# Sample states for the q products: cast by POOL-issued transfers into sixteen own buffers

## What was changed

The 16 states for `s_inter` get 16 bf16 buffers of their own: 15 in the weights' staging buffer (free once all weights are cast) and one in `SUB[2]`. POOL issues one transfer for each state, which reads float32 and writes bf16, eight at position 5 and eight at position 6. The casts on ScalarE and POOL and SyncE's loads 0 to 15 are gone. Since the buffers 0 to 4 lie where the masked values `VM` and `KM[2]` are written at position 7, VectorE waits for the fifth state product before it writes them; the first loads for the update wait for the state products whose buffers they overwrite. The descriptor scratch stays at `dynamic_dma_scratch_size=1024`.

```diff
@@ -187,7 +187,7 @@
             return {n: st.enter_context(nc.semaphore(eng + "_" + n)) for n in names.split()}
 
         pe_s = sems("pe", "xt z_su z_sv z_sg z_q z_k z_v z_rg qkt qt7 sc u o sgu mxt out x1t gate ple si so su7 tout tple tx1 tgate")
-        act_s = sems("act", "sq xta wa vb sv su sg g2 qk qk7 sbf mx dump x1 th s0a so tsq tx1a tth")
+        act_s = sems("act", "sq xta wa vb sv su sg g2 qk qk7 sbf mx dump x1 th so tsq tx1a tth")
         dve_s = sems("dve", "ident xtd wd rotq rotk st6 mv svn vx sc S gst gmv ot mixa d x1 x1b th y vm km s1 b40h b40f b40 wsT wsTs td tx1 tx1b tg ty")
         pool_s = sems("pool", "mhalf ms rstd rms e2 dd qr kr vh ve rs sgm g2 mixb gve grs ms2 rstd2 pt xt e40 s0p vx7 tms")
         d_stg = [st.enter_context(nc.semaphore("d_stg%d" % i)) for i in range(NSTG)]
@@ -195,6 +195,7 @@
         d_rp = [st.enter_context(nc.semaphore("d_rp%d" % i)) for i in range(NSLOT)]
         d_y = [st.enter_context(nc.semaphore("d_y%d" % i)) for i in range(NSLOT)]
         d_st = [st.enter_context(nc.semaphore("d_st%d" % i)) for i in range(5)]
+        d_sb = [st.enter_context(nc.semaphore("d_sb%d" % i)) for i in range(4)]
         d_ss = [st.enter_context(nc.semaphore("d_ss%d" % i)) for i in range(5)]
         d_c = sems("dma", "ld_ident ld_cf ld_gT ld_gln ld_ggn ld_gpost ld_p st_v st_sp st_yt0 st_yt1")
 
@@ -211,7 +212,9 @@
         stg = [stage[:, i * 1024:(i + 1) * 1024] for i in range(4)] + [xst[:], BA[0][:], BA[1][:]]
         stb = stage[:].bitcast(BF16)
         S0f = [stage[:, i * 512:(i + 1) * 512] for i in range(3)] + [SUB[2][:], SUB[3][:]]
-        S0b = [stb[:, 3072 + i * 512:3584 + i * 512] for i in range(4)]
+        S0B_AT = [11, 12, 13, 14, 15, 2, 3, 4, 5, None, 0, 1, 6, 7, 8, 9]
+        S0b = [SUB[2][:].bitcast(BF16)[:, 0:512] if j is None else stb[:, j * 512:(j + 1) * 512] for j in S0B_AT]
+        S0F_SI = {16: 7, 17: 9, 18: 10, 20: 12}
         KRS = stb[:, 5120:5632]
         VM = stb[:, 5632:7680].rearrange("p (b h n) -> p b h n", b=4, h=4)
         KM = [QR[2][:], QR[3][:], stb[:, 7680:8192], KRS]
@@ -377,21 +380,14 @@
 
             def state_load(f):
                 i = f % 5
-                if f == 0:
-                    e.wait_ge(wd, 37)
-                    e.wait_ge(wa, 37)
-                if f == 3:
+                if f in S0F_SI:
+                    e.wait_ge(pe_s["si"], S0F_SI[f])
+                if f == 19:
                     e.wait_ge(dve_s["mixa"], 4)
-                if 5 <= f < 21:
-                    b = f - 5
-                    e.wait_ge(act_s["s0a"] if b % 2 == 0 else pool_s["s0p"], b // 2 + 1)
                 if f >= 21:
                     e.wait_ge(d_ss[i], 16 * len([b for b in range(f - 20) if (16 + b) % 5 == i]))
-                if f < 16:
-                    src = st_in[f].rearrange("h d e -> d h e")
-                else:
-                    gi, h = (f - 16) // 4, f % 4
-                    src = st_in[4 * gi:4 * gi + 4, h].rearrange("b d e -> d b e")
+                gi, h = (f - 16) // 4, f % 4
+                src = st_in[4 * gi:4 * gi + 4, h].rearrange("b d e -> d b e")
                 e.dma_start(out=h4(S0f[i]), in_=src).then_inc(d_st[i], 16)
 
             def state_store(b):
@@ -470,19 +466,13 @@
                     rope_load(pos + 3)
                 if pos + 1 < NPOS:
                     p_load(pos + 1)
-                if pos == SPOS - 1:
-                    for f in range(5):
-                        state_load(f)
-                if pos == SPOS:
-                    for f in range(5, 9):
-                        state_load(f)
                 if pos > SPOS:
                     for b in range(3 * (pos - SPOS - 1), min(16, 3 * (pos - SPOS - 1) + 1)):
                         state_store(b)
                 if pos > 5:
                     y_store(u - 1)
                 if pos == SPOS:
-                    for f in range(9, 20):
+                    for f in range(16, 20):
                         state_load(f)
                 if pos > SPOS:
                     b0 = 3 * (pos - SPOS - 1)
@@ -658,10 +648,10 @@
                 if b == 0:
                     e.wait_ge(dve_s["ot"], SPOS)
                     e.wait_ge(act_s["qk7"], 1)
-                e.wait_ge(act_s["s0a"] if b % 2 == 0 else pool_s["s0p"], b // 2 + 1)
+                e.wait_ge(d_sb[b // 4], 64)
                 o4 = h4(gb(4))
                 for h in range(4):
-                    r = e.matmul(out=o4[:, h, 8 * b:8 * b + 8], lhsT=S0b[b % 4][:, h * 128:(h + 1) * 128], rhs=QK[sl(SPOS)][:, h, 8 * b:8 * b + 8],
+                    r = e.matmul(out=o4[:, h, 8 * b:8 * b + 8], lhsT=S0b[b][:, h * 128:(h + 1) * 128], rhs=QK[sl(SPOS)][:, h, 8 * b:8 * b + 8],
                                  start=(b == 0 and h == 0), stop=False)
                 r.then_inc(pe_s["si"], 1)
 
@@ -1025,13 +1015,6 @@
                 e.wait_ge(pe_s["gate"], pos + 1)
                 e.activation(out=bth(pos)[:], in_=GG[:, og(pos) * 512:(og(pos) + 2) * 512], func=AF.Tanh, scale=0.5).then_inc(act_s["th"], 1)
 
-            def s0(b):
-                f = b
-                e.wait_ge(d_st[f % 5], 16 * (f // 5 + 1))
-                if b >= 4:
-                    e.wait_ge(pe_s["si"], b - 3)
-                e.activation(out=S0b[b % 4], in_=S0f[f % 5], func=AF.Copy).then_inc(act_s["s0a"], 1)
-
             def so():
                 e.wait_ge(pe_s["so"], 1)
                 e.wait_ge(pool_s["mixb"], SPOS)
@@ -1126,32 +1109,18 @@
             sg(4)
             sq(5)
             sbf(4)
-            inter = list(range(0, 16, 2))
             for pos in range(5, NPOS):
                 u = pos - 1
                 if pos > 5:
                     th(u - 1)
                 if pos == SPOS:
                     q7()
-                    s0(inter.pop(0))
                 mx(u)
-                if pos == SPOS:
-                    s0(inter.pop(0))
                 vb(pos)
-                if pos == SPOS:
-                    s0(inter.pop(0))
-                    s0(inter.pop(0))
                 qk(pos)
                 dump(u)
-                if pos == SPOS:
-                    s0(inter.pop(0))
-                    s0(inter.pop(0))
                 sv(pos)
-                if pos == SPOS:
-                    s0(inter.pop(0))
                 su(pos)
-                if pos == SPOS:
-                    s0(inter.pop(0))
                 g2(pos)
                 if pos == SPOS:
                     so()
@@ -1344,7 +1313,7 @@
 
             def s1(b):
                 i = (16 + b) % 5
-                e.wait_ge(d_st[i], 16 * ((16 + b) // 5 + 1))
+                e.wait_ge(d_st[i], 16 * ((16 + b) // 5 - (2 if i else 3)))
                 e.wait_ge(pe_s["su7"], b + 1)
                 e.scalar_tensor_tensor(out=S0f[i], in0=S0f[i], scalar=float(GAM[b % 4] ** 8), in1=gb(4), op0=ALU.mult, op1=ALU.add).then_inc(dve_s["s1"], 1)
 
@@ -1503,8 +1472,7 @@
                 if pos > 5:
                     yadd(u - 1)
                 if pos == SPOS:
-                    e.wait_ge(wd, 37)
-                    e.wait_ge(act_s["wa"], 37)
+                    e.wait_ge(pe_s["si"], 5)
                     e.wait_ge(pool_s["vh"], SPOS + 1)
                     for bb in range(4):
                         m = e.tensor_scalar(out=VM[:, bb], in0=h4(VH[SPOS % 2][:]), scalar1=cfs("bm4")[:, bb:bb + 1], scalar2=None, op0=ALU.mult)
@@ -1634,10 +1602,12 @@
                 e.tensor_tensor(out=rstd2(pos), in0=ms2(pos), in1=mhalf[:, 0:1], op=ALU.pow).then_inc(pool_s["rstd2"], 1)
 
             def s0(b):
-                e.wait_ge(d_st[b % 5], 16 * (b // 5 + 1))
-                if b >= 4:
-                    e.wait_ge(pe_s["si"], b - 3)
-                e.tensor_copy(out=S0b[b % 4], in_=S0f[b % 5]).then_inc(pool_s["s0p"], 1)
+                if b == 0:
+                    e.wait_ge(dve_s["wd"], 37)
+                    e.wait_ge(act_s["wa"], 37)
+                if b == 9:
+                    e.wait_ge(dve_s["mixa"], 3)
+                e.dma_start(out=h4(S0b[b]), in_=st_in[b].rearrange("h d e -> d h e")).then_inc(d_sb[b // 4], 16)
 
             e.memset(mhalf[:], -0.5).then_inc(pool_s["mhalf"], 1)
             e.wait_ge(pool_s["mhalf"], 1)
@@ -1707,31 +1677,31 @@
             chain(5)
             gnr(4)
             pt(5)
+            states = list(range(16))
+
+            def s0s(pos, n):
+                if pos in (SPOS - 2, SPOS - 1):
+                    for _ in range(n):
+                        s0(states.pop(0))
+
             for pos in range(5, NPOS):
                 u = pos - 1
                 qr(pos)
                 mixb(u)
-                if pos == SPOS:
-                    s0(1)
+                s0s(pos, 1)
                 kr(pos)
-                if pos == SPOS:
-                    s0(3)
+                s0s(pos, 1)
                 vh(pos)
-                if pos == SPOS:
-                    s0(5)
-                    s0(7)
+                s0s(pos, 2)
                 if pos + 2 < NPOS:
```

(9 more changed lines are left out.)

## What the kernel has to compute

```python
h = rms_norm(x, norm_pre)
z = h @ w_in                      # 1024 -> 3584: su, sv, sg, q, k, v, rg
a_out = silu(sg) * spatial_gating(gelu(su), gelu(sv), ...)
q, k = rotary(rq, pos), rotary(rk, pos) * RET_DK ** -0.5
# retention, per sequence and head, state s0 of 128 x 128
#   sample tile: o_inter = (q @ s0) * w_q ; s_final = g_chunk * s0 + k^T v
o, s_final = retention(q, k, rv, s0)
b_out = silu(rg) * group_norm(o)
x = x + rms_norm(concat(a_out, b_out) @ w_out, norm_post)
x = x + sigmoid(x @ w_ple_gate) * (p @ w_ple_proj)
```

## Baseline

| what | value |
|---|---|
| time before, median of 3 runs | 484.22 us (481.29 to 485.01) |
| the profiled execution, its own time | 481.27 us |
| its span on the slowest core (core 1) | 479.5 us |
| spans of the eight cores | 470.2 to 479.5 us |
| TensorE matmul, busy | 423.7 us (88%) |
| VectorE, ScalarE, POOL, busy | 295.6, 240.2, 244.8 us (62%, 50%, 51%) |
| chain that ended last | TensorE 65%, DMA 11%, issue 6%, ScalarE 5%, VectorE 4%, POOL 4% |
| moved by DMA | 69.31 MB, mean 145 GB/s |
| 24 us around position 7 (212 to 236 us), TensorE busy | 18.69 us, granted clock 0.93 |
| 24 us before and after it, TensorE busy | 22.95 and 24.00 us |
| state loads, 256 KB each, issue to landing | median 5.2 us |

### Profiler output for the unedited kernel

One profiled execution on the slowest core, in us unless ns is written; L12 is line 12 of the kernel. 1 busy time (PEld: TensorE's weight loads), 2 busy tenths in 40 slices (PEclk: granted clock), 3 DMA queues, 4 the chain that ended last, 5 costly groups with the idle time before them and its releaser, 6 DMA issues.

```text
span 479.5 us, 8611 instructions; the slowest of 8 cores (470.2 to 479.5 us)
## 1 busy us (share of the span) xinstructions
PE 423.7 (88%) x2517; PEld 207.3 (43%) x2517; DVE 295.6 (62%) x600; ACT 240.2 (50%) x319; POOL 244.8 (51%) x322
## 2 busy tenths in 40 slices
PE   2888797589799699998799999999999999999874
PEld 1433353145344254544445454545444445454431
DVE  1486676468554737474476868596867657474744
ACT  3546564267316345555536464636373737364521
POOL 1294244662144837466554747474747474645410
PEclk9999898799999989998899999999999999999999
DMA  7999950998254560416817171717151320201011
GB/s 196 312 292 309 301 199 2 264 347 287 82 164 150 155 176 1 154 35 190 252 43 247 48 248 39 252 36 251 37 197 38 130 73 28 89 0 45 23 45 44
DMA packets 49328, 69.31 MB, mean 145 GB/s; under 512 B 3124, under 2 KB 32860, under 8 KB 49284
## 3 DMA queue, kind: packets, MB, share of 16 engines
q1 hardware_dynamic: 49284, 68.77, 45.3%
HBM read 55.13 MB, written 13.63 MB: 143 GB/s over the span
## 4 chain that ended last, share of the span: by engine, by line
PE 65%; DMA 11%; issue 6%; ACT 5%; DVE 4%; POOL 4%; SPq 4%; ACTq 0%; DVEq 0%; POOLq 0%
PE ps_z L544 32%; PE ps_g L630 12%; PE ps_g L645 8%; DMA s_stage<-w_in 5%; PE ps_g L654 2%; DMA s_stage<-st 2%; SPq L344 2%; DMA s_stage<-w_out 1%; PE ps_t L636 1%; PE ps_g L612 1%; DMA s_x<-x 1%; PE ps_g L610 1%; PE ps_t L619 1%; PE ps_z L907 1%; PE ps_g L917 1%
## 5 line engine op out<-in xcount | busy, mean ns | idle before, releaser
L544 PE MATMUL ps_z<-s_win,s_xt 128*128 128x512 bf16 x952 | 231.6, 391 | 18.1 <-ACT s_win L938 6.1
L544 PEld LDWEIGHTS ps_z<-s_win,s_xt 128*128 128x128 bf16 x952 | 90.8, 100 | 125.9 <-issue 36.5
L630 PE MATMUL ps_g<-s_wout,s_xt 128*128 128x512 bf16 x256 | 63.0, 392 | 2.8 <-ACT s_xt L1010 1.3
L645 PE MATMUL ps_g<-s_wgate,s_xt 128*128 128x512 bf16 x256 | 57.9, 379 | 2.0 <-ACT s_xt L1018 1.5
L1267 DVE TENSOR_TENSOR s_sc<-ps_g,s_dd 128x512 bf16<-128x512 f32 x16 | 11.1, 691 | 46.7 <-PE ps_g L577 46.6
L1026 ACT ACTIVATE s_ba<-ps_g 128x1024 f32<-128x1024 f32 x16 | 16.4, 1026 | 46.2 <-PE ps_g L645 46.2
L630 PEld LDWEIGHTS ps_g<-s_wout,s_xt 128*128 128x128 bf16 x256 | 24.6, 100 | 30.7 <-issue 6.9
L1603 POOL TENSOR_SCALAR s_stat<-s_stat 128x1 f32<-128x1 f32 x17 | 9.1, 538 | 56.2 <-DVE s_stat L1238 56.1
L645 PEld LDWEIGHTS ps_g<-s_wgate,s_xt 128*128 128x128 bf16 x256 | 24.1, 98 | 28.7 <-issue 2.3
L1307 DVE TENSOR_SCALAR s_tmp<-ps_g,s_stat 128x128 f32<-128x128 f32 x68 | 23.2, 404 | 20.2 <-POOL s_stat L1628 20.2
L1594 POOL TENSOR_TENSOR s_kr<-s_tmp 128x512 bf16<-128x512 f32 x16 | 25.2, 1572 | 19.4 <-DVE s_tmp L1228 19.4
(11 more groups left out here) (148 smaller groups left out, 703.7 us busy)
## 6 DMA issues: line engine op xcount, KB each, us to landing
s_x<-x SPq DMA_DIRECT2D x17, 512.0 KB, 5.8
s_stage<-w_in SPq DMA_DIRECT2D x17, 512.0 KB, 12.0
yp<-s_x SPq DMA_DIRECT2D x15, 512.0 KB, 3.0
s_xst<-xT SPq DMA_DIRECT2D x13, 512.0 KB, 4.8
s_stage<-st SPq DMA_DIRECT2D x20, 256.0 KB, 5.2
s_ba<-w_in SPq DMA_DIRECT2D x7, 512.0 KB, 11.8
s_stage<-w_out SPq DMA_DIRECT2D x7, 512.0 KB, 7.1
s_stage<-w_gate SPq DMA_DIRECT2D x6, 512.0 KB, 7.3
```

Of the source, the lines that this page charges most:

```text
L544: m = e.matmul(out=zb(pos, nb), lhsT=A[sl(pos)][:, k, :], rhs=win[:, k, nb * 512:(nb + 1) * 512], start=(k == 0), stop=(k == 7))
L630: m = e.matmul(out=gb(og(pos) + n), lhsT=A[sl(pos)][:, k, :], rhs=wout[:, k, n * 512:(n + 1) * 512], start=(k == 0), stop=(k == 7))
L645: m = e.matmul(out=gb(og(pos) + n), lhsT=A[sl(pos)][:, k, :], rhs=wgate[:, k, n * 512:(n + 1) * 512], start=(k == 0), stop=(k == 7))
```

## A guess before measuring

The prediction reckoned on TensorE's path at the sample tile, with POOL's issues as the larger cost: -7.5 (waits, slow matmuls) + 1.4 (VectorE's wait) + 3 (issues) = -3.1 us, giving 481 us, range 475 to 497.

## Timing with the edit

Slower: a run takes 3.7% more time than it did.

The changed kernel is slower: 499.97 us as the median of 4 runs (498.70 to 504.32) against 482.88 us (481.29 to 485.01) before, a ratio of 1.0367 (95% interval 1.0284 to 1.045), or about 17.7 us. All eight cores are longer: their spans are 489.4 to 497.2 us, where they were 470.2 to 479.5.

A forecast was written before the change was run, and what follows sets the result against it.

The forecast's parts named there:

- The price of an issue, 1.2 us: POOL, positions 5 and 6: eight issues of 1.2 us are 9.6 us against 9.45 us of idle per position.
- 1.5 us per position: POOL's issues at positions 5 and 6: assumed lengthening of the path, 3 us in all.
- The strongest way to the other side: POOL, positions 5, 6: issues wait for scratch, 2.5 us or more each; about 498 us; slower by over 1%: 0.33.
- The removal: Sample tile, position 7: TensorE's 5.2 us of cast waits and most slow matmuls go, about 7.5 us off its path.
- VectorE's new wait: Position 7: mask products wait for the fifth state product, delaying scores' mask, post-norm and the copy TensorE transposes; +1.4 us.
- Half-speed matmuls: TensorE, position 7: eight matmuls twice at half speed after waits, 2.7 us in all, most of it to go.

## Afterwards

### Why the prediction was wrong

The main cause of the measured 499.97 us is that POOL had to wait for room for descriptors. The changed kernel reserves 1024 bytes for the descriptors of POOL's transfers, and an issue that came up while the transfer ahead was under way stood until 0.3 us after that one had landed. This cost POOL 27.7 us of idle in positions 5 and 6, the two that hold the issues, which had some 9 to 11 us to spare each, less what the issues themselves take. With nothing changed but the reserve, 4096 bytes in place of 1024, the same kernel went from a ratio of 1.0367 to 0.9881, which is 4.9% or about 23 us; these two positions went from 69.6 to 46.6 us, again 23 us.

- **The price of an issue, 1.2 us, is the step that failed.** The prediction had no row for it, put eight issues at 9.6 us against 9.45 us of idle, and charged 1.5 us per position, 3 us in all. With the 1024 bytes, issues in a row started 3.4 to 4.0 us apart, and positions 5 and 6 together lost 22.2 us, not 3. Sixteen issues and the idle ahead of them held POOL for 40.6 us, 2.5 us each. With 4096 bytes, an issue took 0.8 us, nearly all of it in POOL's idle time, and a position was about 0.5 us longer than without any transfer, a third of the 1.5 us. So 1.2 us was the price of neither case. An issue has two, by whether there is room, and a value between them fits none.
- **The strongest way to the other side was the true one.** The prediction told of it with its mechanism: issues that wait for the scratch of 1024 bytes, 2.5 us or more for each, about 498 us. The kernel took 499.97 us, and 2.5 us is what an issue held POOL for. That the two times lie so close is in part luck: from its 484.22 us for the kernel before, this way had a loss of 13.8 us, and the ratio gives 17.7 us. The numbers at hand could have carried it further. 512 pieces on 16 DMA engines are 32 for each, and state loads took 5.2 us to land in the kernel before. What a place takes of the 1024 bytes no row gave. By the Trainium skill, page DMA: Bandwidth & Descriptors, section Terms, a descriptor, which tells one DMA engine of one move, is 16 bytes, and POOL's software path writes them to rings in SBUF, so an estimate of 64 places against 33 for one transfer could have been made beforehand. The runs agree with it in that with 1024 bytes no issue went out before the transfer ahead had landed, and with 4096 none waited. With 2048 bytes, 128 places by the estimate, every fourth issue waited, as four transfers don't fit, but on the slowest core it did so while only two were in flight. How the places are given back is not known.
- **The removal was sized nearly right.** It had -7.5 us for TensorE's waits and its half-speed matmuls, and +1.4 us for VectorE's new wait, -6.1 us together. With the transfers left out altogether the kernel took 6.5 us less than before (ratio 0.982 to 0.9913). The two terms were not measured apart. If VectorE's wait cost nothing, as the next point has it, the -7.5 us were some 1 us too many and the +1.4 us made up for it. Position 7 shortened from 31.8 us (core 6) or 34.2 us (core 1) to 26.4 us.
- **VectorE's wait was off the path.** Its mask products did stand 3.98 us for the fifth state product in the changed kernel. But TensorE's transposes of the post-norm's copy, which the prediction had 1.4 us late, began with no idle before them at position 7 (254.87 us there, 231.17 us in the run without transfers). In the changed kernel the copy was done 0.9 us before them. No cost of that wait shows in the traces; no run took it away by itself.
- **Half-speed matmuls were traded, not removed.** The prediction counted most of 2.7 us of them as gone. In the changed kernel TensorE stood 6.7 and 4.7 us for results that hang on POOL, and the eight matmuls behind the second wait took 3.48 us where 1.89 is their time at full clock; the granted clock was 0.88 in positions 5 and 6, where the kernel before had 0.93 and 1.00. With 4096 bytes it was 1.00 in both, and in position 7.

The traffic itself is not a cause. With the same 8448 packets in less time, the kernel with 4096 bytes was the faster one. Nor is it the time that POOL takes to make 512 descriptors, as with room it issued such a transfer in 0.8 us. And with 1024 bytes, but only three quarters of each state in a transfer, issues went out two at a time, POOL's idle ahead of them fell from 27.7 to 13.5 us on the slowest core, and the kernel took 488.6 us in its one comparable execution.

### What to carry to other kernels

When transfers move to POOL's queue, count the descriptors of one transfer for one DMA engine (here 32 pieces and one more) and compare them with the reserve that the program makes: where two did not fit here, an issue held POOL until the one before had landed, and all of POOL's later work with it. Leave a margin: with 2048 bytes, where three fit by the estimate above, every fourth issue still waited, and only 4096 bytes had no wait. Read it in a trace from the spacing of issues in a row and the landings between them, not from the recorded duration of an issue, since the wait stands as idle ahead of the next one, without a releaser or with a wrong one. A reserve that was chosen when nothing used that queue is part of the change, and here the larger one turned a loss of 3.7% into a gain of 1.2% (0.8 to 1.6%).

### What the runs showed of the hardware that was not expected

- An issue by POOL of a casting transfer with 512 pieces took 0.7 to 1.0 us, whatever the room; all the rest was waiting.
- Every issue that waited, with 1024 or 2048 bytes and with smaller transfers, on all eight cores, started 0.30 to 0.36 us after the transfer just ahead of it had landed.
- With 2048 bytes, three issues passed and each fourth waited until 3.4 to 4.7 us after the one just ahead of it, as if for all that was in flight. The fourth did so although the first had landed already, with two in flight. Half of the larger reserve therefore did not give half of the gain: 0.9881 with 4096 bytes, 1.019 with 2048, 1.0367 with 1024. How the places are counted and given back stays open.
- Eight such issues in one position of 23.0 us, with POOL busy 19.50 us of it, made it about 0.5 us longer than the same position without transfers at the same clock (22.5 us, on core 3 of that run).
